# Attention scores of two heads issued alternately on opposite row groups, and one projection split into halves in the late attention steps

### What does this kernel compute?

```python
h = rmsnorm(x, norm_g[l]);  p = split(h @ w_in[l])        # 18 projections, most of width 256
o_a = mla(p["a_cq"], p["a_ckv"], ...)      # 4 heads; scores = q_nope.k_nope (64) + q_rope.k_rope (32)
o_b = diff_attn(p["b_q"], p["b_k"], ...)   # 4 heads with two score maps each, depth 32
o_c = dsa(p["c_q"], p["c_k"], p["c_v"], .) # 4 heads, depth 64, top-k selection as a mask
o_d = d_b * conv3(d_c * d_h)               # short convolution
y = concat([o_a*silu(a_gate), o_b*silu(b_gate), o_c*silu(c_gate), o_d*silu(d_gate)])
x = x + y @ w_out[l]
```

### What does the change do?

- `pair_of_scores` takes the place of `block_scores`. It claims both score banks and issues the matmuls of two heads (in b, the two maps of one head) alternately, so that two that follow each other are on different rows of the array and in different banks.
- For a and c the scores of units i and i+1 are both issued in the even step i, and the odd step has none.
- `d_b` is no longer the side work of step 7 but is done in halves in steps 9 and 10. A "mod" takes step 7, and the others are in steps 8, 11, 12 and (layer 1 only) 13. The weight stream is reordered to match.
- On DVE `conv(2)` moves from behind `subln(1)` (step 9) to ahead of `subln(3)` (step 11).

```diff
                  ("b_v", 256), ("a_gate", 256), "uq", "ukv", ("b_gate", 256), "mod", ("c_gate", 256), ("d_gate", 256),
-                 ("d_c", 256), ("d_h", 256), ("c_q", 256), ("c_k", 256), ("c_v", 256), ("d_b", 256),
-                 "mod", "mod", "mod", "mod", "mod"]
+                 ("d_c", 256), ("d_h", 256), ("c_q", 256), ("c_k", 256), ("c_v", 256), "mod", "mod", ("d_b", 256),
+                 "mod", "mod", "mod"]
...
-        SIDES = {0: "d_c", 1: ("d_h", 0), 2: ("d_h", 1), 3: "c_q", 4: ("c_k", 0), 5: ("c_k", 1), 6: "c_v", 7: "d_b",
-                 8: "mod", 9: "mod", 10: "mod", 11: "mod", 12: "mod"}
-        SIDE = [{i: s for i, s in SIDES.items() if l or i != 12} for l in range(DEPTH)]
+        SIDES = {0: "d_c", 1: ("d_h", 0), 2: ("d_h", 1), 3: "c_q", 4: ("c_k", 0), 5: ("c_k", 1), 6: "c_v", 7: "mod",
+                 8: "mod", 9: ("d_b", 0), 10: ("d_b", 1), 11: "mod", 12: "mod", 13: "mod"}
+        SIDE = [{i: s for i, s in SIDES.items() if l or i != 13} for l in range(DEPTH)]
...
-            def block_scores(q, k):
-
-                b = claim("score")
-                for i, (qq, kk) in enumerate(zip(q, k)):
-                    for q0, out in ((0, b[:, 0:P]), (P, b[:, P:3 * P])):
-                        last = pe.matmul(out, qq[:, q0:q0 + P], kk[:, 0:q0 + P], start=(i + q0 == 0),
-                                         stop=(i + 1 == len(q) and q0 == P))
-                last.then_inc(filled["score"], 1)
+            def pair_of_scores(*terms):
+
+                banks = [claim("score") for _ in range(2)]
+                n = len(terms)
+                for i, sides in enumerate(terms):
+                    for q0 in (0, P):
+                        for b, (q, k) in zip(banks, sides):
+                            last = pe.matmul(b[:, q0:2 * q0 + P], q[:, q0:q0 + P], k[:, 0:q0 + P], start=(i + q0 == 0),
+                                             stop=(i + 1 == n and q0 == P))
+                            if i + 1 == n and q0 == P:
+                                last.then_inc(filled["score"], 1)
...
-                        for m in range(2 * h, 2 * h + 2):
-                            r0 = 32 * (m % 4)
-                            block_scores([bq_t[r0:r0 + 32, m // 4, :]], [bk_t[r0:r0 + 32, m // 4, :]])
+                        rows = [slice(32 * (m % 4), 32 * (m % 4) + 32) for m in (2 * h, 2 * h + 1)]
+                        pair_of_scores([(bq_t[r, h // 2, :], bk_t[r, h // 2, :]) for r in rows])
...
+                        if h % 2:
+                            return
...
-                        p0, r0 = 64 * (h % 2), 32 * h
-                        block_scores([qn_t[p0:p0 + 64, h // 2, :], qrot[r0:r0 + 32, :]],
-                                     [kn_t[p0:p0 + 64, h // 2, :], krot[r0:r0 + 32, :]])
+                        halves_of = [slice(0, 64), slice(64, P)]
+                        rows = [slice(32 * m, 32 * m + 32) for m in (h, h + 1)]
+                        pair_of_scores([(qn_t[p, h // 2, :], kn_t[p, h // 2, :]) for p in halves_of],
+                                       [(qrot[r, :], krot[r, :]) for r in rows])
...
+                        if h % 2:
+                            return
...
-                        p0 = 64 * (h % 2)
-                        block_scores([sq_t[p0:p0 + 64, h // 2, :]], [sk_t[p0:p0 + 64, h // 2, :]])
+                        halves_of = [slice(0, 64), slice(64, P)]
+                        pair_of_scores([(sq_t[p, h // 2, :], sk_t[p, h // 2, :]) for p in halves_of])
...
                     elif part >= 4:
+                        if part == 7:
+                            conv(2)
                         subln(part - 4)
-                        if part == 5:
-                            conv(2)
```

### What does the profiler show before the change?

One profiled execution on the slowest core, in us unless ns is written; L12 is line 12 of the kernel. 1 busy time (PEld: TensorE's weight loads), 2 busy tenths in 40 slices (PEclk: granted clock), 3 DMA queues, 4 the chain that ended last, 5 costly groups with the idle time before them and its releaser, 6 DMA issues.

```text
span 1542.3 us, 26993 instructions
## 1 busy us (share of the span) xinstructions
PE 1451.7 (94%) x11377; PEld 1029.1 (67%) x11377; DVE 561.5 (36%) x1372; ACT 340.6 (22%) x782; POOL 124.4 (8%) x186
## 2 busy tenths in 40 slices
PE   7999999999899999999987999999799998999987
PEld 5787678876645667464366999988475666555543
DVE  2724415254354176173240111111356822333323
ACT  2322312224221232272130001000242313000000
POOL 0310100101410000220020000000200001000000
PEclk9999999999999999999999999999799999999999
DMA  9473854737967301674228999999592055999997
GB/s 293 139 224 104 274 159 110 236 110 245 285 179 244 109 29 31 217 223 166 83 110 329 388 399 393 398 396 406 202 372 71 16 191 216 378 380 373 379 387 274
DMA packets 192940, 366.99 MB, mean 238 GB/s; under 512 B 20782, under 2 KB 150761, under 8 KB 177617
## 3 DMA queue, kind: packets, MB, share of 16 engines
q1 hardware_dynamic: 175728, 323.30, 59.6%
q0 software_dynamic: 11216, 32.49, 6.6%
q10 hardware_dynamic: 5904, 9.92, 1.8%
HBM read 345.26 MB, written 20.40 MB: 237 GB/s over the span
## 4 chain that ended last, share of the span: by engine, by line
PE 79%; DMA 9%; DVE 6%; ACT 3%; issue 2%; POOL 1%; SPq 0%; POOLq 0%; ACTq 0%; DVEq 0%
PE ps_proj L671 29%; PE ps_outp L671 8%; PE ps_proj L1355 7%; PE ps_outp L1355 7%; PE ps_score L1355 7%; DMA ring<-in_exp_w 5%; PE ps_outp L1279 3%; DMA arena<-in_exp_w 2%; PE ps_outp L1451 2%; PE ps_score L855 1%; PE ps_turn L834 1%; PE ps_proj L807 1%; PE ps_proj L921 1%; PE ps_proj L1190 1%; PE ps_score L1279 1%
## 5 line engine op out<-in xcount | busy, mean ns | idle before, releaser
L671 PE MATMUL ps_proj<-h_t,ring 128*128 128x256 f32 (+1 forms) x1184 | 327.0, 434 | 8.5 <-DVE h_t L2447 4.0
L671 PEld LDWEIGHTS ps_proj<-h_t,ring 128*128 128x128 f32 x1184 | 226.5, 193 | 101.2 <-issue 75.5
L1355 PE MATMUL ps_proj<-ring,arena 128*32 128x128 f32 (+2 forms) x1696 | 108.6, 384 | 8.0 <-DMA ring<-in_exp_w 7.0
L1355 PE MATMUL ps_score<-ring,arena 128*32 128x384 f32 (+2 forms) x1696 | 108.3, 381 | 3.8 <-DMA ring<-in_exp_w 3.6
L1355 PEld LDWEIGHTS ps_proj<-ring,arena 128*32 128x32 f32 (+1 forms) x1696 | 98.0, 113 | 19.9 <-DMA ring<-in_exp_w 7.3
L1355 PE MATMUL ps_outp<-ring,arena 128*32 128x384 f32 (+3 forms) x1440 | 105.2, 419 | 3.1 <-DVE arena L2791 1.5
L1355 PEld LDWEIGHTS ps_score<-ring,arena 128*32 128x32 f32 (+1 forms) x1696 | 93.5, 112 | 16.5 <-issue 7.1
L671 PE MATMUL ps_proj<-ring,h_t 128*128 128x256 f32 x448 | 100.1, 381 | 0.0
L671 PEld LDWEIGHTS ps_proj<-ring,h_t 128*128 128x128 f32 x448 | 84.3, 190 | 14.1 <-issue 3.2
L1355 PEld LDWEIGHTS ps_outp<-ring,arena 128*32 128x32 f32 (+1 forms) x1440 | 77.4, 113 | 24.2 <-DVE arena L2791 2.7
L1767 ACT ACTIVATE arena<-ps_proj 128x512 f32<-128x512 f32 (+3 forms) x62 | 34.9, 567 | 246.9 <-PE ps_proj L671 238.9
(11 more groups left out here) (400 smaller groups left out, 1917.7 us busy)
## 6 DMA issues: line engine op xcount, KB each, us to landing
ring<-in_exp_w SPq DMA_DIRECT2D x126, 1024.0 KB, 11.1
ring<-in_ada_w SPq DMA_DIRECT2D x48, 1024.0 KB, 6.2
ring<-in_w_in SPq DMA_DIRECT2D x30, 1024.0 KB, 6.6
arena<-in_exp_w SPq DMA_DIRECT2D x29, 1024.0 KB, 15.2
ring<-in_even_w_in SPq DMA_DIRECT2D x12, 1024.0 KB, 7.2
x_t<-in_exp_w SPq DMA_DIRECT2D x22, 512.0 KB, 19.6
h_t<-in_exp_w SPq DMA_DIRECT2D x10, 1024.0 KB, 12.9
ring<-in_w_out SPq DMA_DIRECT2D x8, 1024.0 KB, 10.4
```

The costliest lines, as they stand in the source:

```text
L671: last = pe.matmul(out, w, a, start=(i == 0), stop=(i == len(pairs) - 1))
L1355: last = pe.matmul(b[p0:p0 + pn, c0:c0 + wn], x_of(p0, lo, pn), w(w0, wn), start=first and p0 not in strip[:i], stop=done and p0 not in st ...
```

### How fast was the old version?

| | |
|---|---|
| median of 3 runs | 1542.23 us (1542.17 to 1549.36) |
| span of the profiled execution | 1542.3 us |
| PE busy | 1451.7 us, 94% of the span |
| DVE, ACT, POOL busy | 36%, 22%, 8% |
| attention steps, layer 0 | from 105.55 us to the first `w_out` product at 183.84 us |
| attention steps, layer 1 | from 301.77 us to 382.00 us |

### What was expected?

PE was taken to bound the kernel, with 79% of the chain that ended last. Savings of 4.6 us in layer 0 and 5.4 in layer 1 made 10.0, taking 1542.2 to 1532.2 us; range 1528.5 to 1538.5.

### Did it help?

Faster: a run takes 0.72% less time than it did.

The changed kernel took 1533.26 us (median of 4 runs, 1531.65 to 1536.29) against 1542.78 us (median of 4) for the kernel before: ratio 0.9928, 95% interval 0.991 to 0.9946. It is faster, by 0.7%. Forecast were 1532.2 us and a range of 1528.5 to 1538.5. Measured again beside the experiments it stood at 0.9925 (0.9906 to 0.9945).

A forecast was written before the change was run, and what follows sets the result against it.

The forecast's parts named there:

- b gains nothing: Scores of b: its two maps already run side by side, 0.86 us for eight records, so alternation saves 0.
- Pairs of a and c at the price of one head: Scores, both layers: a's pair in 1.70 us, c's in 0.85, saving 5.1 us of PE work per layer.
- Step 5: Layer 0, step without scores: transposes start at 138.2, 1.5 us saved, 0.2 lost waiting for DVE's scaling.
- The walk: Step-by-step timing of layer 0, extended to layer 1: w_out at 179.2 against 183.84, and 376.6 against 382.00.
- the DVE chain of step 11: DVE's copy, conv(2), subln(3), output and scaling behind unit 10's transposes: together 3.7 us, ending at 175.4.
- The wait behind step 8: Before unit 8's transposes: scores to transposes stay 4.9 us with two table loads on ACT; PE waits 1.7 us.
- No wait in step 10 and 1.1 us in step 12: Layer 0: half of d_b covers unit 9's scaling before step 10; PE waits 1.1 us for DVE in step 12.
- w_out's slot in layer 1: Slot freed at about 369.6, weights needed at 376.6: wait taken as 0, 2.1 us kept for the range.
- the late steps: Rival, from step 8 on: waits on DVE, ACT and weights take back 4.9 of 10.0 us, giving 1537.1; chance 0.16.
- The late landing: Rival, layer 1: w_out's weights land at 391.6 after a 22.0 us load, giving 1547.2 us; chance 0.05.
- the rival on b: Rival: b's maps did not overlap before, so eight units save up to 0.64 us each, 1527.1; chance 0.03.
- The falling clock: Rival: one stretch at 1.2 GHz in each layer costs up to 1.7 us, giving 1535.6 us; chance 0.06.

The follow-up runs named there:

- pairs one after the other: Changed kernel with alternation taken out: within a pair, four matmul records of one head's term, then four of the other's; ratio to before 0.9921.
- pairs only: Against the kernel before, only the scores of two heads put in one step; side work, weight stream and place of conv(2) as before; ratio 0.9955.

### Why was the prediction right?

The sum was 10.0 us, made of 4.6 and 5.4; the trace has 5.19 and 5.27. Point by point, in the prediction's own steps, with 0.28 us added to the times of the changed kernel's layer 0 (132.35-132.07):

- b gains nothing: right, 0.85 us for its eight records before and after, and the order alternated or not makes no difference. The rule of "TensorE: Matmul & The Clock Gate" in the Trainium skill, section "What overlaps and what doesn't", by which matmuls start in program order, would have b gain with alternation; here neither b nor the kernel with the pairs one after the other shows it, and in both the fifth record as issued starts beside the first and ahead of the second.
- Pairs of a and c at the price of one head: right, 1.71 and 0.86 us. The earlier trace rows had carried the 64-row case.
- Step 5, 1.5 us saved and 0.2 lost: transposes at 138.18, predicted 138.2.
- Step 8's scores 156.26 (156.5), transposes of unit 8 161.17 (161.4), step 10's scores 166.10 (166.4), unit 10's transposes 170.80 (171.2), unit 11's 174.86 (175.4), w_out 178.65 (179.2). The walk was too slow by 0.55 us. By step 8 it is 0.24: subln's row sums cost 1.06 us (154.92 to 155.98) and were priced at 1.17; the transposes of step 7, which follow the projection and not scores, start 0.09 earlier and cost 0.42 us up to the values (151.83 to 152.25), not 0.48. Steps 9 to 11 add 0.16, of which 0.09 again where transposes follow a projection directly (166.68 to 170.52 is 3.84 us, priced 3.93). The last 0.15 is the DVE chain of step 11, priced from operations of the same sizes at 3.7 us behind the transposes and a little shorter.
- The wait behind step 8 with a bracket of 1 to 2 us: 1.65. The distance from step 8's scores to unit 8's transposes is 4.91 us, as before; taking it over unchanged was right. Its cause was half right: the prediction named the table loads, and they are one of two chains that end within 0.34 us of each other.
- No wait in step 10 and 1.1 us in step 12: none, and 0.90. One reading beside it is wrong: before the change step 10 had a wait above a microsecond (1.24), but that of step 9 was 0.80.
- w_out's slot in layer 1: taken as 0 with 2.1 us kept for the range; it was 0.55 and 1.41 us in two executions. The prediction had named a wait for this slot as a sign of being wrong, and the sign came: this step of it failed. That layer 1 still came out at 5.27 against 5.4 us is luck, since the walk was too slow by about as much as the wait took; with 1.41 us it was 4.4.
- The sum was set against a time of 1542.3 us for the profiled execution, which was its span. After the change the execution with a span of 1530.1 us took 1531.65, so a time is about 1.5 us above its span, and the two starting values agreed by chance. The medians of the times differ by 9.5 us, less than the 10.46 of the profiled pair. That pair differs by 12.2 us of span: 10.5 in the first block's attention, 0.3 before step 4, the rest in the last experts, outside of anything that the change touches.

Of the rivals, the late steps did keep some, the waits of 1.65 and 0.90 us, but as much as the walk had given them. The late landing stayed at 0.55 and 1.41 us. The 0.64 us a unit in the rival on b follow from none of its rows; b's unit took 0.85 us after the change and 0.86 before. The falling clock was not seen in these steps of the changed kernel, but it is real here: it took 1.7 us in one experiment (step 9, layer 1) and 1.7 in another (behind step 6's scores, layer 0, twice).

### What carries over to other kernels?

Before pricing a change in the order of small matmuls, measure the distance from one group to the next for each form in the trace: it tells whether they overlap already, and what breaks the overlap (here the change of the number of rows, not the order within a pair). When PE work is taken out of a stretch where another engine closes a ring, walk through the steps with the times of all three engines in hand; the gain of the pairs alone was 7.0 us, and 3.5 more came with side work placed where the waits are, which alone had given 2.2. And each microsecond gained in front of a transfer whose slot is released late can come back as a wait for it: move the release too.

### What did the runs show of the hardware?

- Two times four float32 matmul records of 32 or 64 rows on different row groups into different banks take 0.85 to 0.87 us, as four do, issued alternately or one group after the other. With the heads one after the other the second head's matmuls start 13 to 14 ns behind the first's all the same. A step between 64 and 32 rows ends the overlap even where rows and banks differ: 3.39 us for four such blocks.
- With four blocks in sequence in steps 4 and 6 TensorE's clock fell to 1.2 GHz in layer 0, at 148.1 and 149.6 us in two executions, though PE was busy 16.00 and 15.99 of the 16 us from 132 to 148; the eleven profiles of the other kernels kept 2.4 GHz there. In layer 1 of the same two executions it stayed whole, so the order alone doesn't bring it about.
- At two other places the clock fell in some profiles and not in others with the same work there: in step 9 of layer 1 in the kernel without conv(2) and not in the changed kernel's two profiles, and near 1273 to 1289 us in five of all thirteen profiles. In pairs only:

```profile
1250.00:1278.50 28.50, 23.12 (x128) 15.04 (x127) 11.68 (x47) 14.28 (x28) 0.00 (x0) 1.00 0.43 144
1279.50:1289.00 9.50, 8.72 (x44) 7.21 (x45) 2.09 (x12) 1.88 (x2) 3.88 (x4) 0.51 0.48 190
```

Against the changed kernel, group by group, this costs 4.5 us in pairs only and 2.9 in the other four. So the time of one execution can differ from the sum of the distances by as much; how often it happens in the executions without a trace isn't known. Whether a shift of the work in time brings it about wasn't tried.
